# A decoder layer with a mixture of experts: scatters that add gated rows into the output, and blank matmuls at two begins

### What is the reference?

```python
x = x + merged @ w_o
h2 = rmsnorm(x)
# ... top expert group, two experts in it, a gate for each of the two
def expert_block(xb, e):
    return (silu(xb @ w_gate[e]) * (xb @ w_up[e])) @ w_down[e]
y_rows = map(expert_block, (x_rows, block_expert))
y = zeros.at[buf_tok].add(y_rows * buf_w[:, None])
return x + y
```

### What was edited?

It has two parts. In the first, the output stage stores x (with the attention part added) straight into the kernel's output. The gates are stored in DRAM; for each block GpSimd fetches the gates of the 128 slots by an indirect DMA of 4 bytes each, ScalarE multiplies by them while it copies the result out of PSUM, and the scatter adds its rows to the output rows in DRAM. Each block's gate fetch and scatter come after a wait for the scatter of the block before it. The scratch `y_scratch`, its reload, the two additions for each tile and the closing store are gone; the index work for blocks beyond the 32 is done only if there are any. In the second part TensorE multiplies a zeroed tile, 27 and 10 times in the first stage and 25 and 10 times at the begin of the expert stage, before and after its first transposes.

```diff
@@ norm_and_first_chunk, GpSimd and TensorE
+            nc.gpsimd.memset(blank[:], 0.0).then_inc(blanked, 1)
...
+            pe.wait_ge(blanked, 1)
+            keep_warm(nc, blank, acc[3][:], 27)
             pe.wait_ge(id_loaded, 16)
             turn(0)
+            keep_warm(nc, blank, acc[3][:], 10)
             for t in range(TT):
                 products(t, 0)
@@
+def keep_warm(nc, blank, ps, times):
+
+    for _ in range(times):
+        nc.tensor.matmul(ps, blank[:, 0:P], blank[:], start=True, stop=True)
@@ class ExpertBlocks
     def clear_rows(self, pool):
 
         self.nc.gpsimd.memset(self.rows[:], 0.0).then_inc(self.rows_cleared, 1)
+        for b in range(self.slots):
+            self.nc.gpsimd.memset(self.row_gate[b][:], 0.0).then_inc(self.rows_cleared, 1)
...
-    def store_y(self, pool, i, b, n, column):
-        stored_due = held_value(pool, n * 16)
-        wait(pool, self.stored[b], stored_due)
...
+    def add_y(self, pool, i, b, n, column, previous):
+
+        previous_due = held_value(pool, previous[1] * 16)
+        wait(pool, self.stored[previous[0]], previous_due)
+        self.nc.gpsimd.tensor_copy(self.gate_row_of[b][:], self.gate_idx[:, bass.ds(column, 1)]
+                                   ).then_inc(self.gate_row_ready, 1)
+        self.nc.gpsimd.tensor_copy(self.out_row_of[b][:], self.row_idx[:, bass.ds(column, 1)]
+                                   ).then_inc(self.out_row_ready, 1)
+        due, copied_due = held_value(pool, i + 1), held_value(pool, i + 1)
+        pool.wait_ge(self.rows_cleared, 1 + self.slots)
+        pool.wait_ge(self.gate_row_ready, due)
+        pool.indirect_dma_start(out=self.row_gate[b][:], out_offset=None, in_=self.gate_of_pair,
+                                in_offset=bass.IndirectOffsetOnAxis(ap=self.gate_row_of[b][:, 0:1], axis=0),
+                                bounds_check=2 * S - 1, oob_is_err=False).then_inc(self.gated[b], 16)
+        pool.wait_ge(self.x1_stored, 16 * TT)
+        pool.wait_ge(self.out_row_ready, due)
+        pool.wait_ge(self.y_copied, copied_due)
+        pool.indirect_dma_start(out=self.out,
+                                out_offset=bass.IndirectOffsetOnAxis(ap=self.out_row_of[b][:, 0:1], axis=0),
+                                in_=self.y[:, b, :], in_offset=None, bounds_check=S - 1, oob_is_err=False,
+                                compute_op=ALU.add).then_inc(self.stored[b], 16)
@@
     def copy_y(self, act, i, b, n):
         act.wait_ge(self.used[5], i + 1)
         wait(act, self.stored[b], n * 16)
-        self.nc.scalar.copy(self.y[:, b, :], self.y_ps[:].rearrange("p c n -> p (c n)")).then_inc(self.y_copied, 1)
-
-
-def x1_into_raw(sp, x, blocks_done, x1_dram, raw, loaded, times):
...
+        act.wait_ge(self.gated[b], n * 16 + 16)
+        self.nc.scalar.activation(self.y[:, b, :], self.y_ps[:].rearrange("p c n -> p (c n)"), ACT.Copy,
+                                  scale=self.row_gate[b][:, 0:1]).then_inc(self.y_copied, 1)
@@ route_and_experts, SyncE
-            for b in range(2):
-                sp.wait_ge(x.stored[b], 16 * E // 2)
-            y_rows = y_dram.rearrange("(k t p) d -> t p k d", k=2, p=P)
-            for t in range(TT):
-                sp.dma_start(y_of(t), y_rows[t]).then_inc(y_loaded[t], 16)
@@ GpSimd
+            nc.gpsimd.memset(blank[:], 0.0).then_inc(blanked, 1)
             x.clear_rows(pool)
...
             x.gather(pool, 0, 0, 0)
             x.gather(pool, 1, 1, 1)
+            pool.wait_ge(gates_done, 1)
+            pool.dma_start(gate_dram, gates[:].rearrange("p k t -> p (k t)")).then_inc(gates_stored, 16)
             x.gather(pool, 2, 0, 2)
             x.gather(pool, 3, 1, 3)
-            x.store_y(pool, 0, 0, 0, 0)
+            pool.wait_ge(gates_stored, 16)
+            pool.wait_ge(gate_idx_ready, 1)
+            x.add_y(pool, 0, 0, 0, 0, (1, 0))
...
             with pool.Fori(1, E // 2 - 2) as j:
-                x.store_y(pool, j * 2, 0, j, j * 2)
+                x.add_y(pool, j * 2, 0, j, j * 2, (1, j))
                 x.gather(pool, j * 2 + 4, 0, j * 2 + 4)
-                x.store_y(pool, j * 2 + 1, 1, j, j * 2 + 1)
+                x.add_y(pool, j * 2 + 1, 1, j, j * 2 + 1, (0, j + 1))
                 x.gather(pool, j * 2 + 5, 1, j * 2 + 5)
@@ ScalarE
-            act.wait_ge(x1_loaded, 16 * 4)
-            for t in range(TT):
-                act.wait_ge(added, t + 1)
-                act.dma_start(out[0, t * P:(t + 1) * P, :], x1[:, t, :]).then_inc(out_stored, 16)
-            act.wait_ge(out_stored, 16 * TT)
@@ VectorE
+            def to_gates(cols):
+
+                link(v.tensor_copy(pair_int[:, cols], pair[:, cols]))
+                link(v.tensor_scalar(lane_part[:, cols], pair_int[:, cols], P - 1, 4, ALU.bitwise_and, ALU.logical_shift_left))
+                link(v.tensor_scalar(pair_int[:, cols], pair_int[:, cols], 7, None, ALU.logical_shift_right))
+                v.tensor_tensor(gate_idx[:, cols], pair_int[:, cols], lane_part[:, cols],
+                                ALU.bitwise_or).then_inc(gate_idx_ready, 1)
...
             weights_of_tokens()
+            to_gates(slice(0, E))
             x.x_lower(dve, 0, 0)
...
-            dve.wait_ge(x1_loaded, 16 * 4)
-            for t in range(TT):
-                dve.wait_ge(y_loaded[t], 16)
-                y = y_of(t)
-                for k, done in ((0, first), (1, added)):
-                    v.scalar_tensor_tensor(out=x1[:, t, :], in0=y[:, k, :], scalar=gates[:, k, t:t + 1],
-                                           in1=x1[:, t, :], op0=ALU.mult, op1=ALU.add).then_inc(done, 1)
-                    if k == 0:
-                        dve.wait_ge(first, t + 1)
@@ TensorE
+            pe.wait_ge(blanked, 1)
+            keep_warm(nc, blank, x.ht_ps[:].rearrange("p k n -> p (k n)"), 25)
             x.turn_x(pe, 0, 0, 0)
+            keep_warm(nc, blank, x.ht_ps[:].rearrange("p k n -> p (k n)"), 10)
             pe.wait_ge(counts_held, 1)
```

More of the change, by code:

```diff
@@ L193, in norm_and_first_chunk @@
         transposed, hi_done, lo_done = m.sem("transposed"), m.sem("hi_done"), m.sem("lo_done")
-        warmed = m.sem("warmed")
+        warmed, blanked = m.sem("warmed"), m.sem("blanked")
+        blank = m.sb("blank", [P, NW], F16)
         extra = m.sb("extra", [P, 2, w.SL, NW])
@@ L1396, with __init__ @@
     DIRECT = 6
-    def __init__(self, nc, m, soft, w_gate, w_up, w_down, h2_dram, y_dram, row_idx, y_idx, ident, raw, slots, psum):
-        self.nc, self.slots, self.row_idx, self.y_idx, self.ident = nc, slots, row_idx, y_idx, ident
-        self.h2_dram, self.y_dram = h2_dram, y_dram
+    def __init__(self, nc, m, soft, w_gate, w_up, w_down, h2_dram, gate_dram, out, row_idx, gate_idx, ident, raw, slots, psum, x1_stored):
+        self.nc, self.slots, self.row_idx, self.gate_idx, self.ident = nc, slots, row_idx, gate_idx, ident
+        self.h2_dram, self.gate_of_pair, self.out = h2_dram, gate_dram.rearrange("p (n o) -> (p n) o", o=1), out[0]
         self.w = (w_gate, w_up, w_down)
         self.raw = raw
+        self.x1_stored = x1_stored
         self.w_hi = m.sb("w_hi", [P, 6, self.HALF], F32R)
@@ L1406, in __init__ @@
         self.row_of = [m.sb(f"row_of{b}", [P, 1], U32) for b in range(slots)]
-        self.y_row_of = [m.sb(f"y_row_of{b}", [P, 1], U32) for b in range(slots)]
+        self.out_row_of = [m.sb(f"out_row_of{b}", [P, 1], U32) for b in range(slots)]
+        self.gate_row_of = [m.sb(f"gate_row_of{b}", [P, 1], U32) for b in range(slots)]
+        self.row_gate = [m.sb(f"row_gate{b}", [P, 1]) for b in range(slots)]
         self.xt_hi = m.sb("xt_hi", [P, slots, KC, P], F32R)
@@ L1419, in __init__ @@
         self.used = m.sems("used", 6)
-        self.rows_cleared, self.row_ready, self.y_row_ready = m.sem("rows_cleared"), m.sem("row_ready"), m.sem("y_row_ready")
+        self.rows_cleared, self.row_ready = m.sem("rows_cleared"), m.sem("row_ready")
+        self.out_row_ready, self.gate_row_ready = m.sem("out_row_ready"), m.sem("gate_row_ready")
         self.gathered = soft.sems(f"{m.stage}_gathered", slots)
+        self.gated = soft.sems(f"{m.stage}_gated", slots)
         self.stored = soft.sems(f"{m.stage}_stored", slots)
@@ L1574, in psum_of_experts, with route_and_experts @@
             m.ps("y", [P, D // NW, NW]))
-def route_and_experts(nc, soft, r, w_gate, w_up, w_down, row_idx, y_idx, gates, over, raw, h2_dram, x1_dram, y_dram, out):
+def route_and_experts(nc, soft, r, w_gate, w_up, w_down, row_idx, gate_idx, gates, over, raw, h2_dram, gate_dram, out):
     with ExitStack() as ctx:
@@ L1591, in route_and_experts @@
         beyond_row = m.sb("beyond_row", [P, 2, TT, MOST], F16)
-        vacant, y_row, is_second = (m.sb(n, [P, NB]) for n in ("vacant", "y_row", "is_second"))
+        vacant, pair, is_second = (m.sb(n, [P, NB]) for n in ("vacant", "pair", "is_second"))
+        pair_int, lane_part = (m.sb(n, [P, NB], U32) for n in ("pair_int", "lane_part"))
```

(97 more changed lines are left out.)

### What did one profiled run look like?

The page is one execution under the profiler, slowest core; times in us unless marked ns, Lnnn a source line. Parts: engine busy times, 40 slices in busy tenths (PEclk is TensorE's granted clock), DMA queues, the critical chain, the costliest instruction groups (busy, mean ns, idle before and its releaser), DMA issues. The chain is left out here.

```text
span 1441.3 us, 18468 instructions
## 1 busy us (share of the span) xinstructions
PE 1327.4 (92%) x6594; PEld 1101.4 (76%) x6594; DVE 858.7 (60%) x987; ACT 727.0 (50%) x820; POOL 209.6 (15%) x159
## 2 busy tenths in 40 slices
PE   6999999999789998999999599999999999999970
PEld 5778888888688887787887488888888888888850
DVE  4401111610266663655346698888888888888875
ACT  4412111222266665212433577777777777777730
POOL 0200000000193000000000222222222222222100
PEclk9999999999999999999999699999999999999985
DMA  5231111231300001343531899999999999999958
GB/s 221 73 110 66 48 54 44 88 104 49 105 23 30 1 0 38 119 145 127 166 132 74 337 359 376 374 378 376 378 383 379 382 384 380 379 375 378 372 199 350
DMA packets 78523, 300.94 MB, mean 209 GB/s; under 512 B 17808, under 2 KB 19216, under 8 KB 53904
## 3 DMA queue, kind: packets, MB, share of 16 engines
q1 hardware_dynamic: 62352, 268.89, 50.2%
q0 software_dynamic: 9216, 16.80, 3.1%
q10 hardware_dynamic: 6912, 14.68, 2.6%
HBM read 277.26 MB, written 39.85 MB: 220 GB/s over the span
## 5 line engine op out<-in xcount | busy, mean ns | idle before, releaser
L1493 DVE TENSOR_TENSOR moe_w_lo<-raw,moe_w_hi 128x2048 fp32r<-128x2048 f32 x192 | 430.7, 2284 | 44.4 <-ACT moe_w_hi L1489 44.4
L1489 ACT CAST moe_w_hi<-raw 128x2048 fp32r<-128x2048 f32 x192 | 356.4, 1909 | 7.2 <-DMA raw<-in_w_exp_gate_dram 6.8
L166 DVE TENSOR_TENSOR w_in_lo<-w_in_raw,w_in_hi 128x1024 f32 (+1 forms) x26 | 31.9, 1225 | 229.5 <-ACT w_in_hi L156 228.2
L106 PE MATMUL proj_acc_ps<-w_in_hi,h_hi 128*128 x384 | 149.6, 390 | 0.0
L108 PE MATMUL proj_acc_ps<-w_in_lo,h_hi 128*128 x384 | 149.4, 389 | 0.0
L107 PE MATMUL proj_acc_ps<-w_in_hi,h_lo 128*128 x384 | 149.4, 389 | 0.0
L1463 POOL DMA_INDIRECT y_scratch<-moe_y,moe_y_row_of x32 | 59.3, 1853 | 416.0 <-ACT moe_y L1560 416.0
L106 PE MATMUL moe_gate_ps<-moe_w_hi,moe_xt_hi 128*128 128x512 f32 x256 | 104.6, 408 | 2.8 <-DVE moe_xt_lo L1483 2.8
L106 PE MATMUL moe_y_ps<-moe_w_hi,moe_ht_hi 128*128 128x512 f32 x256 | 101.9, 398 | 2.1 <-DVE moe_ht_lo L1540 2.1
L106 PE MATMUL moe_up_ps<-moe_w_hi,moe_xt_hi 128*128 128x512 f32 x256 | 103.6, 405 | 0.0
L108 PE MATMUL moe_gate_ps<-moe_w_lo,moe_xt_hi 128*128 128x512 f32 x256 | 101.8, 398 | 0.0
(11 more groups left out here) (272 smaller groups left out, 2579.9 us busy)
## 6 DMA issues: line engine op xcount, KB each, us to landing
raw<-in_w_exp_gate_dram SPq DMA_DIRECT2D x64, 1024.0 KB, 9.5
raw<-in_w_exp_up_dram SPq DMA_DIRECT2D x64, 1024.0 KB, 7.8
raw<-in_w_exp_down_dram SPq DMA_DIRECT2D x64, 1024.0 KB, 7.3
w_in_raw<-in_w_in_dram SPq DMA_DIRECT2D x30, 512.0 KB, 3.6
merge_gate<-gates_scratch SPq DMA_DIRECT2D x32, 256.0 KB, 3.3
gates_scratch<-proj_staged ACTq DMA_DIRECT2D x24, 256.0 KB, 2.4
moe_w_hi<-y_scratch SPq DMA_DIRECT2D x6, 1024.0 KB, 10.9
norm_x<-in_x_dram SPq DMA_DIRECT2D x8, 512.0 KB, 11.0
```

What stands on the lines that cost most here:

```text
L106: nc.tensor.matmul(out, a_hi, b_hi, start=first, stop=False)
L166: eng.tensor_tensor(self.lo[:, c % 2, q * self.SL:(q + 1) * self.SL, :], self.raw[:, q % 2] if raw is None else raw, self.hi[:, c % 2, q * ...
L1489: self.nc.scalar.copy(self.w_hi[:, h, :], self.raw[:, h, :]).then_inc(self.w_hi_done[h], 1)
L1493: eng.tensor_tensor(self.w_lo[:, h, :], self.raw[:, h, :], self.w_hi[:, h, :].bitcast(F32), ALU.subtract).then_inc(self.w_lo_done[h], 1)
```

### How fast was the old version?

| what | value |
| --- | --- |
| time, median of 3 runs | 1441.93 us (1440.21 to 1444.43) |
| the profiled execution, its own time | 1443.12 us |
| its span in the trace | 1441.3 us |
| TensorE busy over the span | 1327.4 us (92%) |
| VectorE, ScalarE, GpSimd busy | 858.7, 727.0, 209.6 us |
| share of TensorE in the chain that ended last | 40% |
| TensorE matmul busy, 1200.00 to 1218.05 us | 18.05 us, granted clock 1.00 |
| DMA share and rate in that stretch | 0.98, 368 GB/s |
| TensorE matmul busy, 804 to 812 us | 1.97 us, granted clock 0.50 |
| granted clock, 814 to 816, 816 to 818, 818 to 820 us | 0.50, 0.68, 1.00 |
| first 128x512 matmuls of the first stage: start to start | 0.43 us up to 18.61 us, 0.23 us after it |
| 128x512 matmuls of the first expert: start to start | 0.43 us from 814.49 us, 0.23 us after 817.40 us |
| last operation of the closing sum ends | 1438.2 us |

### What did the forecast say?

The prediction took TensorE to bound the expert stage, and summed 1442 - 34 (closing sum) - 3 (begins) + 66 (loop) = 1471 us, with a range of 1403 to 1515 us.

### Did it help?

New time over old: 1.044, so slower.

| kernel | median, us | runs | ratio to before, 95% interval |
| --- | --- | --- | --- |
| before | 1441.07 | 4 | |
| with the change | 1504.64 (1502.29 to 1509.88) | 4 | 1.044 (1.042 to 1.0459) |

What follows compares the result with a forecast made beforehand.

Steps and rivals of the forecast that it cites:

- A loop that was not there, through scatter and fetch: Each expert block: next gate fetch waits for the previous scatter's landing, ScalarE's output copy for that fetch; TensorE waits too.
- The loop takes 21 us under load: Expert block, copy to copy: 12.8 us plus 7 to 8 for the fetch's landing and 1 for the adding.
- Relief of the queues: Expert stage: longer blocks relieve the queues, loop about 20.2 us against 18.0; thirty blocks of 2.2 us more, plus 66 us.
- The closing sum goes: Kernel's end: reloading, adding and storing after the last scatter vanish; end at about 1407 instead of 1441.3, minus 34 us.
- The begins: First and expert stage starts: half-speed matmuls given back, 1.8 and 1.6 us, less 0.8 for gate-index operations; minus 2.6 us.
- Adding costs 1 us at the landing: Scatter into the output: adding makes its landing 1 us later, a guess; no other cost of adding was counted.
- The other side: Expert stage: fetches land within 5 us, loop closes in 18 us, TensorE stays full; 1405 us; chance of faster 0.37.

### Why the forecast had the right cause and too small a size

The main cause of the measured outcome is a loop through two DMA landings that the change closes in every expert block: GpSimd issues a block's gate fetch only after the scatter of the block before has landed, and ScalarE's output copy waits for that fetch. With that one wait moved behind the fetch and all else kept, the kernel took 1423.9 instead of 1504.6 us, and 1.2% less than the kernel before. The second cause is the adding itself: with the wait moved and a scatter that overwrites instead of adding, the kernel took 1400.2 us, 23.7 us less. The kernel before took 1441.5 us beside the one and 1439.9 beside the other, so this is 22 to 24 us. The two together (the lower row leaves the sum out and is no kernel to use):

| us | fetch behind the wait | fetch ahead of it |
| --- | --- | --- |
| scatter adds | 1504.6 | 1423.9 |
| scatter overwrites | 1469.2 (one run) | 1400.2 |

- *A loop that was not there, through scatter and fetch.* Right. ScalarE waited 112.7 us for fetched gates, and TensorE 71.8 us behind it, each in 15 waits.
- *The loop takes 21 us under load* (1.9 to the scatter, 9.7 plus 1 to land, 1.2 for index copies, 7 to 8 for the fetch). Too small by 4.5 us, for a block that meets full queues. Such a block measured 2.0, 11.0, then 3.4 until the fetch's issue, and 9.1 until the copy: 25.5 us. The larger part is the index copies and the issue, 3.4 instead of 1.2 us: one copy took 2.25 instead of 0.2 us beside VectorE's subtractions.
- *Relief of the queues brings it to about 20.2 us, so 2.2 us a block and 66 us in all.* This is the step that failed: the term for the loop was too small by a third. Relief came, but not as a steady state: 15 long blocks of 24.4 to 26.8 us alternate with short ones of 16.7 to 18.2. The 31 gaps between copies grew from 558.7 to 656.7 us, 3.2 us each and 98 us in all. TensorE's standing still is 71.8 us of this, near the 66. What the forecast put at nothing is the clock: behind each of the 15 waits TensorE ran at 1.2 GHz, which by the starts of its matmuls cost 1.2 to 2.7 us a time and about 30 us in all. Against that, a block in which nothing waits takes 17.7 instead of 18.0 us, some 10 us less over the stage, for a reason that is open.
- *The closing sum goes, minus 34 us.* It was minus 29.1. The last adding scatter landed 5.8 us after its issue (4.9 foreseen), and the span ended 6.2 us after that, where 1 to 2 were foreseen; what fills the 6.2 us is open.
- *The begins give 2.6 us.* With the blank matmuls alone the kernel was 3.1 us faster (0.9974, 0.9961 to 0.9987), so the size was about right. The changed kernel is 6.6 us ahead at the second expert's transposes; the trace with blank matmuls alone is 1.6 us ahead there, and where the other 5 us come from is open.
- *Adding costs 1 us at the landing and nothing else.* Wrong: the sum has no term for its load on the queues. With the loop kept, an overwriting scatter took 35.5 us less (one run); with the wait moved, 23.7 us less. GpSimd's queue held the DMA engines 68.2 instead of 44.7 us for the same bytes, the weights landed in 11 to 13 instead of 7.7 to 10.1 us, and ScalarE had to wait for them. The 4-byte fetches cost nothing outside the loop: without them, and with the adding, 1427.0 us.
- *The other side: fetches land within 5 us under load, the loop closes in 18 us, and the kernel takes 1405 us.* The condition did not hold, because the fetch of the long block took 9.0 us to land. The time is about what the kernel reaches with the fetch ahead of the wait and no adding, 1400.2 us. It needed both.

Forecast and result in one line: 1441 - 6.6 + 97.8 - 29.1 = 1503 us in the traces, where the forecast had 1442 - 3 + 66 - 34 = 1471. The loop's term alone makes up the 32 us between them. The tail saved 5 us less than foreseen and the stretch ahead of it 4 us more, and that these nearly cancel is luck.

That the wait for the scatter has to stand somewhere is not in doubt: two experts may add to one row. The Trainium skill ("DMA: Bandwidth & Descriptors", Rules for kernel authors) says that an accumulating DMA reads its destination and writes it later with nothing held in between, and that one must wait for the earlier DMA's semaphore. No run here left that wait out; the runs only show that it can stand behind the fetch.

### What carries over to other kernels?

When a change puts a DMA's landing between two steps of a loop, add up the landings under load all the way round, before counting what it saves at the end; and put a fetch ahead of every wait that it does not need. Here the gates are read from a tensor that no scatter writes, and moving one wait behind their fetch gave back 81 us. A DMA that adds is not the plain DMA of the same bytes: alone on the queues the last scatter held the DMA engines 1.6 to 1.7 us with the adding and 0.6 us without, and beside full queues each cost about 0.7 us more. Where TensorE would stand still as long as here, 4 to 6 us, charge TensorE's half-speed matmuls behind it as well, here 1.2 to 2.7 us a time.

### What did the runs show of the hardware?

- GpSimd's queue carries the gathers of rows, the gate fetches and the scatters, 16.8 MB in 10272 packets. When the scatters added instead of overwriting, the same packets took 23.5 us more of all 16 DMA engines, 0.73 us for each of the 32 scatters, in a stage where the DMA share was 0.98 and 0.99. The last scatter, alone on the queues, took 1.7 instead of 0.6 us of the engines for the same 144 packets, and landed after 6.4 instead of 3.2 us.
- GpSimd's copy of one column of indices took 0.17 to 0.2 us when VectorE was idle and 2.25 us beside VectorE's subtractions of 2.3 us each, three of which ran one behind the other from 1227.85 to 1234.55 us; the copies ended where one of them did (1230.19 and 1232.39 us). The Trainium skill ("SBUF — State Buffer", Who interferes with whom) says that a VectorE instruction with two SBUF inputs contends with a GpSimd instruction that reads SBUF; both inputs of these subtractions are in SBUF, and the trace agrees.
- The end of the span does not follow the landing of the last scatter. From the last copy to the end it was 14.0 us with the adding scatter, which landed 5.8 us after its issue, and 15.0 us with the overwriting one and the fetch first, which landed after 3.2. One instruction packet of 0.01 MB moved in the changed kernel's last 16 us. The Trainium skill ("Runtime: NRT & Kernel Launch", Instruction fetch mechanics) says that a taken branch whose target is outside the prefetched window forces a fetch before execution goes on. By the traces it is not what fills this time: in the kernel without gate fetches no instruction packet moved from the last copy to the end, and still 15.1 us passed, 6.7 of them after the landing of the last scatter at 1418.4 us. What does is open.
- Not explained: where nothing waits, an expert block takes 17.7 us in the kernels with the new scatter and 18.0 to 18.1 us in the kernel before and in the one with blank matmuls alone. Back-to-back 128x512 matmuls start 0.227 us apart in the one and 0.232 in the other, both at a granted clock of 1.00. That is 10 us over the stage, and no experiment isolated it.
